# mLSTM outputs with tokens as rows, and three later places in the global order of the delta rule

## The chip, the cores and the metric

The kernel runs on one core of one Trainium2 chip. The time is the device time of one execution in microseconds (us). Three executions of the kernel before took 3790.86, 3784.46 and 3788.64 us: the median is 3788.64. One more execution was profiled; it took 3786.46 us, and the span of its instructions is 3784.6 us.

## The reference, cut to what matters

The program computes a transformer block (two attentions and a product-key retrieval of experts), and behind it two more layers: a gated delta rule (GDN) with a feed-forward part, and an mLSTM with a feed-forward part. All is float32. The change touches the delta rule's order of work and the mLSTM's output. For every head the mLSTM computes, in chunks of 64 tokens,

```python
num = s_inter[..., None] * einsum('bhck,bhkv->bhcv', q_c, c_mat) + einsum('bhij,bhjv->bhiv', w_intra, v_c)
den = s_inter * einsum('bhck,bhk->bhc', q_c, n_vec) + sum(w_intra, axis=-1)
h_c = num / maximum(abs(den), exp(-m_row))[..., None]
...
hs = rms_norm(hs, w_norm.reshape(MLSTM_HEADS, MLSTM_DV)) * sigmoid(o)
return hs.reshape(b, t, MLSTM_V_DIM) @ w_out
```

`num` has 128 columns for each token, `den` is one number for each token, and the norm is a mean of squares over the 128 columns. The kernel leaves out the running maximum, so that the bound under `den` is 1. Up to rounding, `rms_norm(num/d)` is `num` times the inverse root of `mean(num^2) + eps*d^2` with `d = max(|den|, 1)`: one factor for each token.

## The kernel before, in words

The kernel is written as one list of steps (`ORDER`), which a recording layer fills: `do(kind, ...)` appends a step, and each engine then runs through the list and issues what it has to do for each step. So every engine (PE for matmuls, DVE, ACT, POOL, and the SP queue for DMAs) keeps to one global order and waits on semaphores. The list comes from generators that `merge` interleaves: every stream has a number of steps as its weight, and the one with the least share of its weight done gives the next step. `yield 2` in a stream thus means that about two of its steps of other streams' work come in between; a weight below a stream's real number of steps lets its end lag behind the other streams.

Dense products are split in three (`Xh,wh`, `Xl,wh`, `Xh,wl`): weights arrive by DMA as `raw`, ACT rounds them to `wh`, DVE makes the rest `wl`, and PE runs three instructions per 128 rows of weights. PSUM has eight banks: three (ring `PD`) for dense products, five (ring `PA`) for all else; a ring hands out its buffers in the order in which they were given back.

**Delta rule.** Eight pairs of heads, `p` = 0 to 7, over ten stages `t`. In stage `t` the dense products of pair `t` are merged with `levels_gdn(t-1)`, which inverts the triangular matrix of each chunk (pair products `qk,xr`, the turned keys `cst,xr`, own blocks on DVE with the reductions `own`, the matmul `tb,cst`, then three levels), and with `scan_gdn(t-2)`, the recurrence over nine chunks (`vd,tb`, `dd,vn`, `vn,ke`, then `st,qk` of the next chunk, which needs the state `st` that DVE copies or updates). In stage 0 `gates_gdn` makes the gates' rows.

**mLSTM.** Four pairs of heads over five stages. In stage `t` the dense products of pair `t` (`dense_ml`, of pair `t-1` for the output gate `z`, and the output product of pair `t-2`) are merged with `chains(t)`: first `out_ml(t-2)`, then `chain_ml(t-1)`. The chain holds two heads of 64 tokens as 128 rows. Per chunk `c` it adds to the state (`ml_state`: `bv,ke` and, for the sums, `ones,ke`, 128 columns each) and makes the outputs (`ml_scan`: `dd,bv` and `ec,st` for `num`, `dd,ones` and `ec,st` again for `den`). The outputs have the 128 value columns as partitions and tokens as columns, so `den` is made 128 times over, by a stationary matrix of ones. ACT copies `num` to `vd` and takes `|den|`; per group of three chunks DVE bounds it (`ml_div`), ACT inverts it by logarithm and exponent, DVE multiplies (`ml_times`), ACT squares (`ro<-vd`), PE sums the squares over partitions by a matmul with ones (`ro,ones`, 384 columns), ACT makes the inverse root over 384 columns, POOL multiplies by `z`, DVE gates (`ml_gate`), and ACT and DVE split the result into `ogh` and `ogl`, which feed the output product.

In the names of the rows, `bank` is a PSUM bank, `cst` a constant (the identity in transposes), `H` the residual stream, `X` its norm. `bank<-dd,bv` names the operands of one matmul. A source-level matmul in plain float32 is two instructions of PE; those of the dense products are one each. Line 108 (111 for transposes), 129, 135 and 145 are the helpers through which all steps go, so tiles tell more than lines.

Of the kernel before, what the change touches and what calls it, by code (L numbers as in the profile page):

```python
# [9 lines left out]
ALU = mybir.AluOpType  # L10
# [42 lines left out]
              x_in0="gj0", x_in2="gj1", lq="fs0", nd="fs1", x_in1="spill0", x_in3="spill1", ab="eq", abf="eq", cand="eq", if_f="eq", picked="eq", top_c="eq")  # L53

# [302 lines left out]
def build(nc, X, out, scratch, scratch2, scratch3):  # L357
    ctx = ExitStack()
    with ctx:
# [1136 lines left out]
        def dense_gdn(t):  # L1496
# [38 lines left out]
            for p, ns in ((t, (0, 1, 2, 3)), (t - 2, (4, 5))):  # L1535
# [7 lines left out]
                for n in ns:  # L1543
# [5 lines left out]
                    for hf, (a, b) in enumerate(HALVES):  # L1549
# [46 lines left out]
        def levels_gdn(p):  # L1596
            TB.take(p), KE.take(p)
            if p == 0:
                yield 6
# [35 lines left out]
            yield 2  # L1635
# [160 lines left out]
        ST1 = Ring([alloc("st", 256) for _ in range(3)])  # L1796
        RO1 = Ring([alloc("ro", 384) for _ in range(2)])
# [8 lines left out]
        EC1, DD1, BV1, KE1 = (Ring([alloc(n, 9, 128) for _ in range(2)], given=gates_done) for n in ("ec", "dd", "bv", "ke"))  # L1806
        DEN1 = Ring([alloc("den", 9, 128)], given=gates_done)
# [6 lines left out]
        top[0] = ml_end  # L1814
# [84 lines left out]
        def divided(p, g):  # L1899

            do("ml_times", p, g)
            if g < 2:
                ml_squares(p, g)

        def ml_squares(p, g):
            key = ("mout", p, g)
            RO1.take(key)
            squares_ahead(key, RO1.at[key], RO1.before[key], three(flat_pair(VD1.at[p]), g), 1.0 / 128, ("mnum", p, g))

        def out_ml(p):  # L1910
            def inverse(g):
                do("rms_inv", ("mout", p, g))
                do("times_z", ("mout", p, g))

            def gate(g):
                do("ml_gate", p, g)
                RO1.give(("mout", p, g), ("mog", p, g, 1))
# [6 lines left out]
            inverse(1)  # L1924
            DEN1.give(p, ("mnum", p, 2))
            yield 2
            gate(0)
            ml_squares(p, 2)
            yield 1
            gate(1)  # L1930
            sums_now(("mout", p, 2))
            yield 1
            inverse(2)
            yield 2
            gate(2)
            yield 1
# [5 lines left out]
            VD1.give(p, ("mog", p, 2, 1))  # L1942
            ZM.give(p, ("mogl", p, 1))

        def chain_ml(p):
            EC1.take(p), DD1.take(p), BV1.take(p), KE1.take(p), DEN1.take(p)
# [25 lines left out]
            for c in range(9):  # L1972
# [3 lines left out]
                PA.take(("mo", p, c))  # L1976
                do("ml_scan", p, c)
                PA.give(("mo", p, c), ("mden", p, c))
# [3 lines left out]
                if c in (3, 6, 8):  # L1982
                    do("ml_div", p, (c + 1) // 3 - 1)
                if c in (4, 7):
                    divided(p, c // 3 - 1)
                if p == 3 and c in (6, 7):
                    g = c - 6
                    sums_now(("mout", 3, g))
                    do("rms_inv", ("mout", 3, g))
                    do("times_z", ("mout", 3, g))  # L1990
                if p == 3 and c in (7, 8):
                    g = c - 7
                    do("ml_gate", 3, g)
                    RO1.give(("mout", 3, g), ("mog", 3, g, 1))
# [20 lines left out]
        divided(3, 2)  # L2015
        ml_squares(3, 2)

        def last_third():
            yield
            yield  # L2020
            yield
            sums_now(("mout", 3, 2))
            do("rms_inv", ("mout", 3, 2))
            do("times_z", ("mout", 3, 2))
            yield
            yield
            do("ml_gate", 3, 2)
# [5 lines left out]
        ROOM[1] = room_at, more_room(("up1", "down1"), 1, 3, (("mo", 3, 8), ("msn", 3, 7), ("mnum", 3, 2)), room_at)  # L2033
# [4 lines left out]
        ENGINES = ("pe", "dv", "ac", "po")  # L2038

# [22 lines left out]
        def pe_program(pe):  # L2062
# [316 lines left out]
            def ml_state(p, c):  # L2379
# [4 lines left out]
                pe.mm(ps[:, 0:128], KE1.at[p][:, c, :], BV1.at[p][:, c, :])  # L2384
                pe.mm(ps[:, 128:256], KE1.at[p][:, c, :], ONES).then_inc("msn", p, c)

            def ml_scan(p, c):
                g = c // 3
                ps = PS[clear(pe, PA, ("mo", p, c))]
# [5 lines left out]
                bv, dd, ec = BV1.at[p][:, c, :], DD1.at[p][:, c, :], EC1.at[p][:, c, :]  # L2395
# [1415 lines left out]
```

## Time and profile before

| | |
|---|---|
| three runs | 3784.46, 3788.64, 3790.86 us |
| profiled execution | 3786.46 us, its span 3784.6 us |
| PE, matmuls | 3556.2 us busy, 94% of the span |
| PE, weight loads beside them | 3248.6 us |
| DVE | 2403.0 us, 63% |
| ACT | 1594.9 us, 42% |
| POOL | 714.7 us, 19% |
| mean granted clock of TensorE | 0.973 of full speed |

The delta rule stands at about 1846 to 2706 us of the span, the first feed-forward part behind it to 3091, the mLSTM at 3091 to 3435, the last feed-forward part to the end. A PE that is 94% busy is read by stretches: where a stretch is full, work taken off PE shortens it; where PE waits, the row with the wait names who released it. The busy time of one PE instruction holds its way through the array, which overlaps with the next; what an instruction costs in a full stretch is the distance from one weight load's start to the next one's.

### The profile page before, as it was taken

The numbers are of one execution on the slowest core, as the hardware profiler recorded it, in microseconds if no ns is written. First come the engines' busy times: TensorE is split into PE (matmuls) and PEld (weight loads), VectorE is DVE, ScalarE is ACT, GpSimd is POOL, SyncE is SP. The second block draws the span as 40 slices with busy tenths as digits, with TensorE's granted clock in tenths as the row PEclk, the third lists the DMA queues.
The fourth block names the chain that finished last, engine by engine and source line by source line (L and its number), as shares of the span: only waits on it lengthen the run. The fifth ranks groups of instructions, "written<-read, shape, count | busy, mean of one in ns | idle before, by whom it ended". The sixth has DMA issues, their size and how long they took to land. (4 is left out here: it accounts for less than half of the span.)

```text
span 3784.6 us, 56145 instructions
## 1 busy us (share of the span) xinstructions
PE 3556.2 (94%) x22389; PEld 3248.6 (86%) x22389; DVE 2403.0 (63%) x4760; ACT 1594.9 (42%) x2949; POOL 714.7 (19%) x586
## 2 busy tenths in 40 slices
PE   8999999999999999999879899998899999989999
PEld 6777878999898999999778788887799999977888
DVE  6664349997768888888766677665643433455342
ACT  5555334337863333333444444443432335454231
POOL 0000004775443333333111111111000001110000
PEclk9999999999999999999889999998999999999999
DMA  3122224777889898999221222221232212212231
GB/s 123 62 67 73 89 84 136 243 238 245 266 291 342 312 354 314 339 325 339 91 75 53 63 66 65 63 61 34 69 95 90 90 46 66 64 56 79 94 100 67
DMA packets 232580, 541.98 MB, mean 143 GB/s; under 512 B 18792, under 2 KB 120936, under 8 KB 232320
## 3 DMA queue, kind: packets, MB, share of 16 engines
q1 hardware_dynamic: 128848, 355.38, 28.7%
q0 software_dynamic: 37440, 136.33, 10.1%
q10 hardware_dynamic: 66032, 46.68, 3.9%
q8 instruction: 178, 2.92, 0.3%
q14 instruction: 82, 0.67, 0.1%
HBM read 492.08 MB, written 46.25 MB: 142 GB/s over the span
## 5 line engine op out<-in xcount | busy, mean ns | idle before, releaser
L108 PE MATMUL bank<-Xh,wh 128*128 128x384 f32 (+3 forms) x3424 | 1166.3, 341 | 43.9 <-DVE Xl L135 21.5
L108 PE MATMUL bank<-Xl,wh 128*128 128x384 f32 (+3 forms) x3424 | 1110.9, 324 | 0.0
L108 PE MATMUL bank<-Xh,wl 128*128 128x384 f32 (+3 forms) x3424 | 1110.8, 324 | 0.0
L129 ACT ACTIVATE wh<-raw 128x1024 fp32r<-128x1024 f32 (+1 forms) x632 | 587.9, 953 | 656.2 <-PE bank L108 566.9
L135 DVE TENSOR_TENSOR wl<-raw,wh 128x1024 fp32r<-128x1024 f32 (+1 forms) x539 | 576.7, 1088 | 408.0 <-ACT wh L129 404.2
L108 PEld LDWEIGHTS bank<-Xh,wh 128*128 128x128 f32 x3424 | 659.8, 193 | 122.0 <-issue 67.9
L108 PEld LDWEIGHTS bank<-Xh,wl 128*128 128x128 f32 x3424 | 658.4, 192 | 29.5
L108 PEld LDWEIGHTS bank<-Xl,wh 128*128 128x128 f32 x3424 | 660.0, 193 | 26.7 <-issue 0.8
L135 DVE TENSOR_TENSOR H<-H,bank 128x272 f32<-128x272 f32 (+3 forms) x379 | 181.6, 483 | 332.3 <-PE bank L108 330.7
L108 PE MATMUL bank<-aah,wh 128*128 128x384 f32 x1024 | 349.7, 341 | 16.3 <-DVE wl L135 13.4
L108 PE MATMUL bank<-aal,wh 128*128 128x384 f32 x1024 | 346.7, 339 | 0.0
L108 PE MATMUL bank<-aah,wl 128*128 128x384 f32 x1024 | 343.0, 335 | 0.0
L135 POOL TENSOR_TENSOR wl<-raw,wh 128x1024 fp32r<-128x1024 f32 x93 | 230.6, 2481 | 484.5 <-ACT wh L129 484.3
L108 PE MATMUL bank<-fh,wh 128*128 128x256 f32 (+2 forms) x784 | 247.7, 316 | 0.0
L108 PE MATMUL bank<-fh,wl 128*128 128x256 f32 (+2 forms) x784 | 247.4, 316 | 0.0
L108 PE MATMUL bank<-fl,wh 128*128 128x256 f32 (+2 forms) x784 | 247.4, 316 | 0.0
L108 PEld LDWEIGHTS bank<-aah,wh 128*128 128x128 f32 x1024 | 192.5, 188 | 27.2 <-DVE wl L135 15.2
L185 POOL DMA_INDIRECT row<-in_v_rows,idx x128 | 157.2, 1228 | 270.9 <-DVE acc L145 241.0
L108 PEld LDWEIGHTS bank<-aah,wl 128*128 128x128 f32 x1024 | 194.0, 189 | 0.0
L108 PEld LDWEIGHTS bank<-aal,wh 128*128 128x128 f32 x1024 | 193.8, 189 | 0.0
L185 POOL DMA_INDIRECT row<-in_u_rows,idx x128 | 152.2, 1189 | 208.5 <-DVE row L181 188.4
L181 DVE SCALAR_TENSOR_TENSOR row<-row,xt 128x1024 f32<-128x1024 f32 x128 | 173.0, 1358 | 12.1 <-DMA row<-in_u_rows,idx 12.1
(351 smaller groups left out, 5713.4 us busy)
## 6 DMA issues: line engine op xcount, KB each, us to landing
raw<-in_u SPq DMA_DIRECT2D x128, 512.0 KB, 4.2
raw<-in_v SPq DMA_DIRECT2D x128, 512.0 KB, 5.2
raw<-in_up SPq DMA_DIRECT2D x64, 512.0 KB, 3.6
raw<-in_down SPq DMA_DIRECT2D x64, 512.0 KB, 3.5
scratch<-gb ACTq DMA_DIRECT2D x12, 2048.0 KB, 11.2
gj<-scratch SPq DMA_DIRECT2D x32, 768.0 KB, 8.3
raw<-in_w_gdn SPq DMA_DIRECT2D x48, 512.0 KB, 3.6
raw<-in_w_att SPq DMA_DIRECT2D x36, 512.0 KB, 3.5
```

The lines of the kernel that those rows point to most:

```text
L108: return Issued(self, self.q and self.q.matmul(out, l, r, start=start, stop=stop), 1)
L129: return Issued(self, self.q.activation(out, in_, func, **kw), 1)
L135: return Issued(self, self.q and self.q.tensor_tensor(out, a, b, op), 1)
L181: return Issued(self, self.q and self.q.scalar_tensor_tensor(out=out, in0=a, scalar=1.0, in1=b, op0=ALU.mult, op1=ALU.mult, accum_out=tota ...
L185: return Issued(self, self.q and self.q.indirect_dma_start(out, None, in_, bass.IndirectOffsetOnAxis(ap=rows, axis=0)), 16)
```

## The change

In the mLSTM the operands of the scan change places, so that tokens are the rows of the result and the 128 value columns its columns. `bv` gets a 129th column of ones (width 132), so that the state and the scan carry `den` as a 129th column: one matmul for the state, two for the scan (one in chunk 0). Three chunks share one PSUM bank, which is held until its rows are scaled. `ml_stats` takes `|den|` of three chunks (128x3), three squares with a running sum on ACT, and three small steps on DVE; `ml_rows` makes the inverse root on 128x3 (ACT) and scales the rows out of PSUM (DVE); `ml_turn` turns them back by three PE transposes per group, and DVE gates out of PSUM. `ml_div`, `ml_times`, `ml_gate`, the sums `ro,ones` and POOL's product with `z` are gone from the mLSTM.

```diff
             def ml_state(p, c):
-                pe.mm(ps[:, 0:128], KE1.at[p][:, c, :], BV1.at[p][:, c, :])
-                pe.mm(ps[:, 128:256], KE1.at[p][:, c, :], ONES).then_inc("msn", p, c)
+                pe.mm(ps[:, 0:129], KE1.at[p][:, c, :], BV1.at[p][:, c, 0:129]).then_inc("msn", p, c)
...
             def ml_scan(p, c):
-                for x, o in ((bv, 0), (ONES, 128)):
-                    i = pe.mm(ps[:, o:o + 128], x, dd, True, c == 0)
-                    if c:
-                        i = pe.mm(ps[:, o:o + 128], ST1.at[p, c][:, o:o + 128], ec, False, True)
+                o = ps[:, 132 * n:132 * n + 129]
+                i = pe.mm(o, DD1.at[p][:, c, :], BV1.at[p][:, c, 0:129], True, c == 0)
+                if c:
+                    i = pe.mm(o, EC1.at[p][:, c, :], ST1.at[p, c][:, 0:129], False, True)
...
+            def ml_turn(p, g):                                   # PE
+                ps = PS[clear(pe, PA, ("mt", p, g))]
+                pe.wait_ge("mrow", p, g)
+                for n in range(3):
+                    i = pe.tr(ps[:, n * 128:(n + 1) * 128], flat_pair(VD1.at[p])[:, 3 * g + n, :], IDENT)
...
+            def ml_rows(p, g):                                   # DVE
+                dv.wait_ge("mrinv1", p, g)
+                dv.tt(three(flat_pair(VD1.at[p]), g), mo3(p, g)[:, :, 0:128],
+                      MS1[:, 3 * g:3 * g + 3].unsqueeze(2).to_broadcast([128, 3, 128]), ALU.mult).then_inc("mrow", p, g)
...
+            def ml_stats(p, g):                                  # ACT
+                ac.act(DE1[:, 3 * g:3 * g + 3], mo3(p, g)[:, :, 128], ACT.Abs).then_inc("mden", p, g)
+                for n in range(3):
+                    i = ac.act(SQ1[:, n, :], mo3(p, g)[:, n, 0:128], ACT.Square, scale=math.sqrt(1.0 / 128),
+                               accum=MS1[:, 3 * g + n:3 * g + n + 1])
...
+            def ml_rows(p, g):                                   # ACT
+                ac.act(m, m, ACT.Ln).then_inc("mlnr", p, g)
+                ac.act(m, m, ACT.Exp, scale=-0.5).then_inc("mrinv1", p, g)
...
         def out_ml(p):
-            divided(p, 2)
-            sums_now(("mout", p, 0))
-            sums_now(("mout", p, 1))
+            rows_done(p, 2)
             yield 1
-            inverse(0)
...
+            turn_gate(p, 0)
+            yield 1
+            turn_gate(p, 1)
             yield 2
+            turn_gate(p, 2)
             yield 2
```

In the delta rule numbers of the order change: the first squares of the queries and keys, the start of the levels, the step behind `own_spread`, and three weights.

```diff
-                                after(8 + late, lambda p=p, n=n: l2_squares(p, n))
+                                after(12 + late, lambda p=p, n=n: l2_squares(p, n))
...
         def levels_gdn(p):
-            if p == 0:
-                yield 6
+            yield 12 if p == 0 else 2
...
-            yield 2
+            yield 3
...
-                streams.append((gates_gdn(), 22))
+                streams.append((gates_gdn(), 19))
-                streams.append((levels_gdn(t - 1), 34 + 6 * (t == 1)))
+                streams.append((levels_gdn(t - 1), 34 + 3 * (t == 1)))
-                streams.append((scans(t), 8 * (t > 2) + 26 * (t < 10)))
+                streams.append((scans(t), 7 * (t > 2) + 26 * (t < 10)))
```

On PE, one chunk of the mLSTM's scan between dense products stood so before (`dd` weights within the chunk, `ec` the decayed queries, `st` the state, `bv` the values):

```order
L108 MATMUL bank<-Xl_68,wh_56 128x256
L108 MATMUL bank<-Xh_67,wl_57 128x256
L108 MATMUL bank<-dd_290,bv_292 128x128
L108 MATMUL bank<-ec_288,st_277 128x128
L108 MATMUL bank<-dd_290,ones_61 128x128
L108 MATMUL bank<-ec_288,st_277 128x128
L108 MATMUL bank<-Xh_67,wh_56 128x256
```

The same place in the changed kernel:

```order
L111 MATMUL bank<-Xh_67,wh_52 128x256
L111 MATMUL bank<-Xl_68,wh_52 128x256
L111 MATMUL bank<-Xh_67,wl_53 128x256
L111 MATMUL bank<-bv_293,dd_291 128x129
L111 MATMUL bank<-st_278,ec_289 128x129
L111 MATMUL bank<-Xh_67,wh_52 128x256
```

Four matmuls of 128 columns became two of 129, with the operands exchanged; the dense products around them are the same.

On ACT, at the end of the chain of the mLSTM's pair 2, where the next stage's output work begins (`den` the bounded denominators, `wh` rounded weights, `ro` the squares and inverse roots, `z` the output gate), there stood before:

```order
L129 ACTIVATE vd_271<-bank 128x128
L129 ACTIVATE den_296<-bank 128x128
L129 ACTIVATE wh_52<-raw_51 128x512 x2
L129 ACTIVATE wh_54<-raw_49 128x1024
L129 ACTIVATE den_296<-den_296 128x384 x2
L129 ACTIVATE ro_279<-bank,eps_62 128x384
L129 ACTIVATE ro_279<-ro_279 128x384
L129 ACTIVATE ro_280<-bank,eps_62 128x384
L129 ACTIVATE ro_280<-ro_280 128x384
L129 ACTIVATE ro_279<-vd_271 128x384
```

And in the changed kernel (`de` is `|den|`, `ms` the mean squares):

```order
L132 ACTIVATE de_281<-bank 128x3
L132 ACTIVATE ro_279,ms_280<-bank 128x128 x3
L132 ACTIVATE wh_52<-raw_51 128x512 x2
L132 ACTIVATE wh_54<-raw_49 128x1024
L132 ACTIVATE ms_280<-ms_280 128x3 x2
L126 ACT_TABLE_LOAD
L132 ACTIVATE z_273<-bank 128x256
```

The third group's squares no longer stand behind two groups' inverse roots and a gate; they read PSUM as soon as chunk 8 is there. Over the program ACT has 97 table loads in place of 93.

On DVE, in the delta rule around the first state of pair 2's scan (`st<-bank`, the copy that PE's `st,qk` waits for; `bb` and `dd` belong to the levels of pair 3, `own` are the reductions of its own blocks, `z` is the gate of pair 1), the rows before:

```order
L135 TENSOR_TENSOR bb_221<-bank,dd_233 128x384
L135 TENSOR_TENSOR bb_221<-sq_69,bb_221 128x384
L135 TENSOR_TENSOR dd_233<-bank,dd_233 128x384
L145 SCALAR_TENSOR_TENSOR z_203<-vd_201,cols_59,ro_218 128x192 x2
L145 SCALAR_TENSOR_TENSOR z_203<-vd_201,cols_59,ro_219 128x192 x2
L135 TENSOR_TENSOR wl_57<-raw_50,wh_56 128x512 x2
L141 TENSOR_SCALAR yc_207<-xc_206,cols_59 128x528
L155 TENSOR_REDUCE own_216<-tb_235 128x24
L145 SCALAR_TENSOR_TENSOR z_203<-vd_201,cols_59,ro_220 128x192 x2
L145 SCALAR_TENSOR_TENSOR yc_207<-xc_206,cols_59,yc_207 128x528 x3
L155 TENSOR_REDUCE own_216<-tb_235 128x24 x2
L152 COPY st_213<-bank 128x128 x2
```

And in the changed kernel:

```order
L138 TENSOR_TENSOR wl_57<-raw_50,wh_56 128x512 x2
L144 TENSOR_SCALAR yc_207<-xc_206,cols_59 128x528
L138 TENSOR_TENSOR bb_221<-bank,dd_233 128x384
L138 TENSOR_TENSOR bb_221<-sq_69,bb_221 128x384
L138 TENSOR_TENSOR dd_233<-bank,dd_233 128x384
L148 SCALAR_TENSOR_TENSOR yc_207<-xc_206,cols_59,yc_207 128x528
L148 SCALAR_TENSOR_TENSOR z_203<-vd_201,cols_59,ro_220 128x192 x2
L148 SCALAR_TENSOR_TENSOR yc_207<-xc_206,cols_59,yc_207 128x528 x2
L158 TENSOR_REDUCE own_216<-tb_235 128x24
L155 COPY st_213<-bank 128x128 x2
L158 TENSOR_REDUCE own_216<-tb_235 128x24
```

Two of the three reductions moved behind the copy of the state, and the gates and weight splits stand between the groups of `bb` and `dd` where they stood behind all of them.

## Rows read from the trace of the kernel before

**Rows 1.** The page's first part, PE: busy us (share of span), instructions.

```profile
PE 3556.2 (94%) x22389; PEld 3248.6 (86%) x22389; DVE 2403.0 (63%) x4760; ACT 1594.9 (42%) x2949; POOL 714.7 (19%) x586
```

**Rows 2.** Stretches, mLSTM: us, busy PE, PEld, DVE, ACT, POOL; clock, DMA.

```profile
3170.00:3180.00 10.00, 10.00 (x87) 10.00 (x87) 2.87 (x6) 2.94 (x11) 0.00 (x0) 1.00 0.18 54
...
3340.00:3350.00 10.00, 9.68 (x47) 8.39 (x47) 2.86 (x6) 7.99 (x11) 1.22 (x3) 0.69 0.00 0
```

**Rows 3.** Timeline, mLSTM, PE and its weight loads: start, us, instruction.

```profile
3234.71 0.19 PEld L108 LDWEIGHTS bank<-Xh,wl 128*128 128x128 f32 x1
3234.83 0.31 PEld L108 LDWEIGHTS bank<-dd,bv 128*128 128x128 f32 x2
3235.06 0.30 PEld L108 LDWEIGHTS bank<-dd,ones 128*128 128x128 f32 x2
3235.28 0.19 PEld L108 LDWEIGHTS bank<-Xh,wh 128*128 128x128 f32 x1
...
3228.36 0.36 PEld L111 LDWEIGHTS bank<-cst,vd 128*128 128x128 f32 x3
3228.69 0.36 PEld L111 LDWEIGHTS bank<-cst,kd 128*128 128x128 f32 x3
...
3213.09 0.62 PEld L108 LDWEIGHTS bank<-cum,cst 8*128 8x128 f32 x4
3213.93 0.19 PEld L108 LDWEIGHTS bank<-Xh,wh 128*128 128x128 f32 x1 [0.23 <-DVE wl L135]
...
3195.11 1.46 PE L108 MATMUL bank<-ro,ones 128*128 128x384 f32 x4
3196.11 0.58 PE L108 MATMUL bank<-Xh,wh 128*128 128x272 f32 x1
```

**Rows 4.** Waits of PE, 3130 to 3386 us: us in total, times, longest.

```profile
PE bank L108 <- ACT ro L129: 10.5, 4, 4.5
```

**Rows 5.** Timeline, mLSTM, PE after a wait: [idle before <-releaser].

```profile
3340.32 1.62 PE L108 MATMUL bank<-ro,ones 128*128 128x384 f32 x2 [4.49 <-ACT ro L129]
...
3384.47 0.89 PE L108 MATMUL bank<-ro,ones 128*128 128x384 f32 x2 [1.28 <-ACT ro L129]
...
3392.49 0.55 PE L108 MATMUL bank<-ogh,wh 128*128 128x256 f32 x1 [5.89 <-DVE ogl L135]
```

**Rows 6.** Groups by shape: xcount | busy us, mean ns | idle before.

```profile
L129 ACT ACTIVATE den<-bank 128x128 f32<-128x128 f32 x36 | 9.8, 272 | 0.0
...
L129 ACT ACTIVATION_READ_ACCUMULATOR s<-s,sc 128x1 f32 x96 | 18.3, 190 | 0.0
...
L129 ACT ACTIVATE lb<-lb 128x36 f32<-128x36 f32 x1 | 0.2, 233 | 0.0
...
L135 DVE TENSOR_TENSOR vd<-vd,den 128x384 f32<-128x384 f32 x12 | 6.7, 555 | 9.5 <-ACT den L129 9.5
```

**Rows 7.** Timeline, ACT, a table load and its neighbours.

```profile
3339.65 0.53 ACT L129 ACTIVATE ro<-vd 128x384 f32<-128x384 f32 x1 [1.11 <-DVE z L145]
3340.19 1.28 ACT L129 ACT_TABLE_LOAD   x1
3341.49 0.38 ACT L129 ACTIVATE z<-bank 128x256 f32<-128x256 f32 x1
```

**Rows 8.** Waits of PE in the delta rule: us in total, times, longest.

```profile
PE bank L108 <- DVE st L152: 23.9, 6, 6.4
PE bank L108 <- DVE rc L145: 20.7, 20, 2.2
PE bank L108 <- DVE ux L152: 11.5, 1, 11.5
```

**Rows 9.** Timeline, delta rule, DVE up to the state's copy, and PE.

```profile
2180.64 0.56 DVE L135 TENSOR_TENSOR bb<-sq,bb 128x384 f32<-128x384 f32 x1 [1.69 <-DMA sq<-scratch]
...
2188.57 1.57 DVE L155 TENSOR_REDUCE own<-tb 128x24 f32<-128x384 f32 x2
...
2190.68 0.44 PE L108 MATMUL bank<-st,qk 128*64 128x128 f32 x4 [3.41 <-DVE st L152]
```

More of the change, by code:

```diff
@@ L1795, in build @@
         OX1 = Ring([alloc2("og", 2, 528)])
-        ST1 = Ring([alloc("st", 256) for _ in range(3)])
-        RO1 = Ring([alloc("ro", 384) for _ in range(2)])
+        ST1 = Ring([alloc("st", 132) for _ in range(3)])
+        SQ1, MS1, DE1 = alloc("ro", 3, 128), alloc("ms", 9), alloc("de", 9)
         work = top[0]
@@ L1805, in build @@
         gates_done = (("mdup", 2, 1),)
-        EC1, DD1, BV1, KE1 = (Ring([alloc(n, 9, 128) for _ in range(2)], given=gates_done) for n in ("ec", "dd", "bv", "ke"))
-        DEN1 = Ring([alloc("den", 9, 128)], given=gates_done)
+        EC1, DD1, BV1, KE1 = (Ring([alloc(n, 9, w) for _ in range(2)], given=gates_done) for n, w in (
+            ("ec", 128), ("dd", 128), ("bv", 132), ("ke", 128)))
         ml_end = top[0]
@@ L1813, in build @@
         OX1.place(3, (last_h, last_l), ("mo", 2, 8))
-        top[0] = ml_end
+        top[0] = max(ml_end, end)
         XQ3 = Ring([r.rearrange("p a b c -> p (a b c)")[:, i:i + 272] for r in QD1.bufs for i in (0, 272)],
@@ L1897, in dense_ml, with rows_done, turn_gate @@
                 OX1.give(p, ("dense", g))
[L1899 to L1908, printed above, removed]
-        def out_ml(p):
[L1911 to L1917, printed above, removed]
-            divided(p, 2)
-            sums_now(("mout", p, 0))
-            sums_now(("mout", p, 1))
+        def rows_done(p, g):
+            do("ml_rows", p, g)
+            PA.give(("mo", p, g), ("mrow", p, g))
+        def turn_gate(p, g):
+            PA.take(("mt", p, g))
+            do("ml_turn", p, g)
+            PA.give(("mt", p, g), ("mog", p, g, 1))
+        def out_ml(p):
+            rows_done(p, 2)
             yield 1
-            inverse(0)
-            inverse(1)
-            DEN1.give(p, ("mnum", p, 2))
+            turn_gate(p, 0)
+            yield 1
+            turn_gate(p, 1)
             yield 2
[L1927 to L1933, printed above, removed]
+            turn_gate(p, 2)
             yield 2
-            gate(2)
-            yield 1
             OX1.take(p)
@@ L1941, in out_ml @@
             out1_ready.add(p)
-            VD1.give(p, ("mog", p, 2, 1))
+            VD1.give(p, ("mtr", p, 2))
             ZM.give(p, ("mogl", p, 1))
         def chain_ml(p):
-            EC1.take(p), DD1.take(p), BV1.take(p), KE1.take(p), DEN1.take(p)
+            EC1.take(p), DD1.take(p), BV1.take(p), KE1.take(p)
             for g in range(3):
@@ L1975, in chain_ml @@
                     yield 1
-                PA.take(("mo", p, c))
+                if c % 3 == 0:
+                    PA.take(("mo", p, c // 3))
                 do("ml_scan", p, c)
-                PA.give(("mo", p, c), ("mden", p, c))
                 if c:
@@ L1981, in chain_ml @@
                 yield 1
[L1982 to L1994, printed above, removed]
+                if c in (3, 6):
+                    rows_done(p, c // 3 - 1)
+                if c % 3 == 2:
+                    do("ml_stats", p, c // 3)
+                if p == 3 and c in (5, 8):
+                    turn_gate(3, c // 3 - 1)
             if p == 3:
@@ L2038, in build, with mo3 @@
         ENGINES = ("pe", "dv", "ac", "po")
+        def mo3(p, g):
+            return PS[PA.at["mo", p, g]][:, 0:396].rearrange("p (c x) -> p c x", c=3)
         def program(e, steps):
@@ L3044, in dv_program @@
                 gdn_split=gdn_split, gw_split=gw_split, gw_bias=gw_bias, ml_if=ml_if, ml_softplus=ml_softplus, ml_logf=ml_logf,
-                ml_decay=ml_decay, ml_pairs=ml_pairs, ml_state=ml_state, ml_div=ml_div, ml_times=ml_times, ml_gate=ml_gate,
+                ml_decay=ml_decay, ml_pairs=ml_pairs, ml_state=ml_state, ml_stats=ml_stats, ml_rows=ml_rows, ml_turn=ml_turn,
                 ml_split=ml_split))
```

82 lines of the change are left out of this document (40 added, 42 removed).

## The prediction

> **What bounds the kernel now.** The page's first part comes first: PE is 94% busy, the next engine, DVE, 63% [rows 1]. A whole-span share does not say where a saving counts, so the next view is the table of stretches. In the middle of an mLSTM stage PE is busy 10.00 of 10.00 us at full clock, with DVE and ACT under 3 us each [rows 2]: there its own work is the bound. The third view is the waits of PE, which tells what bounds the borders between stages: in the mLSTM nearly all of its waiting is for the squares `ro`, 10.5 us in four waits [rows 4]. The longest, 4.49 us, is followed by a stretch in which the granted clock is 0.69 and PE does 47 matmuls where it does 87 in a full one [rows 5, 2]. In the delta rule the waits are many: for the first copy of the state (`st`, 23.9 us in six), for the scan's residue `rc` (20.7 us in twenty), and once 11.5 us at the own blocks of pair 0 [rows 8]. There DVE's queue is the bound: the state's copy stands behind the levels' work and a wait for a DMA [rows 9].
>
> **Part 1, the matmuls of the mLSTM.** The price of a matmul in a full stretch is the distance of weight loads. Two instructions (one float32 matmul of 128 columns) take from 3234.83 to 3235.06 and from 3235.06 to 3235.28: 0.225 us for each matmul. A dense instruction takes 0.12 us (3234.71 to 3234.83), and three transposes 0.33 us, so one is 0.11 us [rows 3]. Two sums over 384 columns take 1.00 us to the next product's start (3195.11 to 3196.11), and that product itself, whose weights came late, stands for 0.58 us; I take 0.64 us for a sum, between 0.50 and 0.79 [rows 3].
>
> Per pair of heads there were 8 x 2 matmuls for the state and 9 x 2 + 8 x 2 for the scan, 50 in all, and 3 sums: 50 x 0.225 + 3 x 0.64 = 13.2 us. Now there are 8 + 9 + 8 = 25 matmuls of 129 columns and 9 transposes. What 129 columns cost no row shows. The lower end is 0.225 us, the row of 128. The upper end is the next wider float32 matmul, 192 columns: two of them take 0.84 us (3213.09 to 3213.93), so 0.42 us each [rows 3]. One column more is far nearer to the lower end: I take 0.227. Then 25 x 0.227 + 9 x 0.11 = 6.7 us, and the saving is 6.5 us for a pair, **26 us** for four. With the upper end it is 26 - 100 x 0.193 = 7 us. All of it is on the path where PE is full [rows 2], and pair 3's stage is full for most of its scan too.
>
> The Trainium skill (TensorE: Matmul & The Clock Gate, "Back-to-back issue gap") has about 81 ns for a matmul of 128 columns in a stream of weight loads and matmuls; by that a float32 matmul of two instructions would be 0.16 us and the whole saving near 20 us. The rows above have 0.11 us for one instruction, and the sum goes by them.
>
> **Part 2, the borders.** Three of the four waits for `ro` stand at the beginnings of stages 2, 3 and 4, where PE has the sum of the third group and this one waits for two groups' inverse roots and a gate, since its buffer is freed by that gate. The fourth, 1.28 us, is in pair 3's own stage [rows 5]. The sum is gone, and PE next waits for the scaled rows of group 2 at the third `ml_turn`. From chunk 8 on, the new chain is: `|den|` 0.27, three squares of 0.27 with 0.19 for reading the sum, a table load 1.28, two small ACT steps of at most 0.23, and DVE's scaling 0.56 [rows 6, 7]. That is 0.27 + 1.38 + 1.28 + 0.46 + 0.56 = 3.95 us, with the hand-overs some 4.5, and up to 1.5 us more where a weight split stands ahead. PE has 54 dense instructions and six transposes in between, by the order: 54 x 0.12 + 0.66 = 7.1 us. So I count the three waits as gone: **-9.2 us** (10.5 - 1.28). With them goes the low clock behind the longest: a mean of 0.69 over 10 us is 6.2 us at half clock, **-3.1 us** [rows 2]. Both come back in part if ACT is late.
>
> **Part 3, the last pair.** There is nothing left to merge with, so the chain itself is the path: PE waits 5.89 us for `ogl` of the first half [rows 5]. On ACT two weight splits and two inversions stood ahead of the split into `ogh`; now the split stands directly behind the squares. I expect a wait of about 3 us (gates, two copies, two differences), and 1 us less at the second half, where POOL's product is gone: **-3.9 us**.
>
> **Part 4, what is added.** `ml_rows` waits on DVE for ACT's inverse root, with weight splits, the residual sums and the state queued behind it. In stages 1 to 3 the order has 24 dense instructions and three matmuls for a chunk, 24 x 0.12 + 3 x 0.227 = 3.6 us, about the chain without its last step (3.4 us); the state has a chunk of slack, so it costs nothing there. In the last stage a chunk has 12 dense instructions, 2.1 us, and two waits of some 1.6 us stand ahead of the residual sums whose three banks PE needs: together with the fourth wait of part 2 that has gone, **+2 us**; its ends are 0 and +8 (four chains laid bare). Four more table loads of 1.28 us lie on ACT [rows 7], which is busy for 3 to 8 of 10 us in the stretches shown [rows 2] and loses 132 activations of 128 to 384 columns for 74 shorter ones, by the order: nothing. The Trainium skill (ScalarE: Activation LUTs, "What ACT_TABLE_LOAD costs") adds a drain of about 1.38 us to every switch; here the activation ahead ends at 3340.18, the load runs from 3340.19 to 3341.47, and the next begins at 3341.49, so the trace shows none. With it the four would be 10.6 us of ACT's time. POOL's 24 products and DVE's half of the state are off the path.
>
> **Part 5, the delta rule's order.** Nothing is added or removed; queues change. The levels start two steps later, so their pair products move 21 to 25 dense instructions nearer to the first `st,qk` (0.12 us each: up to 3 us less time for DVE), while two of three reductions (1.57 us for two), the DMA wait of 1.69 us and a part of DVE's lateness leave the way to the copy [rows 9]. By that queue the wait of 3.41 us falls by about 1.5. Five pairs: -7.5 us. The reductions now stand nearer to `tb,cst`, which stood without a wait: +0.6 us each, +3. Pair 0's 11.5 us [rows 8] shrinks by the 38 instructions that `tb,cst` now stands later, -4.5 us; but pair 0's last two levels stand as 24 matmuls in a row with no dense product between, each waiting for DVE: +3.5 us. Together **-5.5 us**. The ends, from the same rows: the three waits of rows 8 all gone (-56), or each of the scan's 72 steps a wait of the mean `rc` kind (+74). I take the queue's sum and a spread of 12 us around it.
>
> **The sum.** -26 - 9.2 - 3.1 - 3.9 + 2 - 5.5 = -45.7 us against the profiled 3786.5 us gives 3740.8. That execution stands 2.2 us under the median of the three runs, 3788.64; so against runs: **3743 us**.
>
> **The rivals.**
> - *The borders keep a wait.* For it: ACT is the busiest at the borders, and between the squares and the root stand two weight splits that wait for a free buffer of their own. Against: 7.1 us of PE's work in between. If each of four borders keeps 3 us, the clock stays low behind one, and wide columns cost 0.25 us: 12 + 3 + 2 = 17 less: 3760.
> - *The delta rule gains far more.* For it: 56 us in three kinds of wait that all hang on DVE's order. Against: DVE's work is the same, so a wait that goes at one place mostly comes back at the next. With half of these waits gone, 28 us in place of 5.5: 3720.
> - *The delta rule's order turns against PE*, the other side. The mechanism: with the reductions and convolutions now behind the state's copy, DVE meets `rc` late in every chunk. The place is the scan of all eight pairs, 72 steps; the price the mean wait for `rc` there is now, 20.7/20 = 1.04 us [rows 8]. At 72 x 1.04 = 75 us it outweighs the mLSTM's 40, and the time would be 3788.6 - 40 + 75 = 3823; it decides from 0.56 us a step. Against: twenty of these waits are there already and are in the time, and DVE is idle for a third of the span [rows 1].
> - *The change doesn't do what it says*: a matmul of 129 columns costs as one of 192. Then 19 us are missing: 3762; it falls to the first rival's time.
>
> **How the numbers follow.** The forecast has 0.60, the first rival and the fourth together 0.18, the richer delta rule 0.15, the one on the other side 0.07 (its milder forms included). Measurement tells 0.2% (7.6 us) from no change; faster by more than that means under 3781, where all but the rival on the other side and the tail of the first lie: 0.92. The same: 0.04, slower: 0.04. The range reaches from the richer delta rule, 3718, to a little over the first and the fourth, 3770.
>
> **What would show it.** In the changed profile: PE's instructions in the mLSTM with `bv,dd` 128x129 at the distance of 0.23 us for a matmul (right) or 0.3 and more (wrong); no wait for `ro` in the mLSTM, and one under 1 us ahead of the third `cst,vd` of a border; the clock near 1.00 behind the border of stage 4; the mLSTM part about 40 us shorter. In the delta rule `st L152` below 18 us in total, the wait at pair 0's `tb,cst` near 7 us, a new wait of a few us at its last levels, and the part's length within 12 us of 5.5 less. The prediction is wrong if the mLSTM part is less than 30 us shorter, or if the delta rule moves by more than 20 us.

## The result, and the profile after

The changed kernel takes **3738.9 us** (median of four runs, 3736.6 to 3741.4), the kernel before 3789.1 us (four runs, 3784.5 to 3790.9). The ratio is 0.9867, with a 95% interval of 0.9855 to 0.9879. The prediction had 3743 us and a range of 3718 to 3770.

The first part of the page after answers to [rows 1]. PE is busy for 22 us less, and the span is 50 us shorter, so over half of the gain, 28 us, is time in which PE stood idle.

```profile
PE 3534.3 (95%) x22201; PEld 3232.7 (87%) x22201; DVE 2404.5 (64%) x4784; ACT 1572.7 (42%) x2931; POOL 706.5 (19%) x562
```

Where the 50 us went is read from PE's timeline, between the same instructions in both traces: the first dense product behind the wait for `Xl` that opens each part.

| part | before, us | after, us | difference |
|---|---|---|---|
| delta rule (1852.81 to 2719.04; 1852.08 to 2713.11) | 866.2 | 861.0 | -5.2 |
| ffn 0 | 372.6 | 371.3 | -1.3 |
| mLSTM (3091.67 to 3435.12; 3084.41 to 3385.26) | 343.5 | 300.9 | **-42.6** |

**The mLSTM** did nearly what was forecast (-40.2). Of the 42.6 us, PE's busy time there fell by 26.8 (309.9 to 283.1) and its idle time by 15.8. Weight loads of PE in a full stretch, which answer to [rows 3] (start, us, instruction):

```profile
3219.40 0.19 PEld L111 LDWEIGHTS bank<-Xh,wl 128*128 128x128 f32 x1
3219.52 0.30 PEld L111 LDWEIGHTS bank<-bv,dd 128*128 128x128 f32 x2
3219.74 0.30 PEld L111 LDWEIGHTS bank<-st,ec 128*128 128x128 f32 x2
3219.97 0.19 PEld L111 LDWEIGHTS bank<-Xh,wh 128*128 128x128 f32 x1
```

From `bv,dd` to `st,ec` is 0.22 us and on to the next product 0.23: a matmul of 129 columns stands as long as one of 128 did. The waits of PE in the mLSTM part after, in us, times, longest, answer to [rows 4]; those of 10.5 us for `ro` are gone:

```profile
PE bank L111 <- DVE H L138: 5.8, 6, 1.7
PE bank L111 <- DVE wl L138: 3.4, 2, 2.0
...
PE bank L111 <- DVE ogl L138: 1.0, 1, 1.0
PE bank L114 <- DVE vd L138: 0.4, 1, 0.4
```

**The delta rule** has the forecast length and not the forecast inside. The waits of PE in it, which answer to [rows 8]:

```profile
PE bank L111 <- ACT vn L132: 25.8, 8, 6.5
PE bank L111 <- DVE st L148: 22.0, 6, 4.3
PE bank L111 <- DVE rc L148: 17.0, 18, 1.3
...
PE bank L111 <- DVE ux L155: 4.8, 1, 4.8
```

The first copy of the state (`st` at the copy's line) took 23.9 us in six [rows 8] and is down to 0.6. In its place stand `vn`, ACT's copy of the scan's first values (7.6 us before), and `st` at L148, which is DVE's later update of the state (8.3 us before). PE's timeline of one middle period, from the own blocks of one pair to those of the next, shows both:

```profile
2181.73 1.01 PE L111 MATMUL bank<-tb,cst 128*128 128x504 f32 x2
...
2195.97 0.69 PE L111 MATMUL bank<-st,qk 128*64 128x128 f32 x4 [4.25 <-DVE st L148]
...
2268.92 0.76 PE L111 MATMUL bank<-dd,vn 128*128 128x128 f32 x2 [4.56 <-ACT vn L132]
...
2280.76 1.01 PE L111 MATMUL bank<-tb,cst 128*128 128x504 f32 x2
```

Such a period is 99.0 us. Before it was 94.6 in the mean (2097.78 to 2476.40, four periods, 378.6 us), now four take 396.1 us: **17.5 us lost**. The way from pair 0's own blocks to pair 2's shrank from 157.5 to 143.6 us, and the end behind pair 7's from 152.8 to 145.0. The -5.2 us is what is left of these. It is small beside the spread of single traces, but it shows twice: e8 below, whose delta rule is that of the changed kernel, has 860.9 us, and two more traces with the order of before have 865.8 (e1) and 871.5 (e9).

Each long wait also costs clock. Stretches of 4 us about the first one (us, busy PE, PEld, DVE, ACT, POOL; granted clock, DMA):

```profile
2189.00:2193.00 4.00, 2.71 (x22) 2.31 (x21) 3.96 (x4) 3.88 (x7) 4.00 (x4) 1.00 0.26 34
2193.00:2197.00 4.00, 1.03 (x6) 0.74 (x7) 3.71 (x7) 0.74 (x2) 1.74 (x2) 0.61 0.57 175
2197.00:2201.00 4.00, 4.00 (x21) 4.00 (x21) 1.06 (x3) 0.68 (x2) 0.00 (x0) 0.54 0.07 21
2201.00:2205.00 4.00, 4.00 (x35) 3.50 (x34) 1.36 (x4) 1.89 (x4) 0.00 (x0) 1.00 0.00 0
```

Behind the wait PE does 21 matmuls in 4 us where it does 35 in the next 4: the granted clock is at the lower level, 1.2 GHz, for most of the 8 us from 2193 to 2201. The mean clock of each of these four periods is 0.95; the four before had 0.97, 0.99, 0.97 and 0.95.

What makes `vn` late is on ACT (the first timeline below), and what makes `st` late is on DVE (the second) beside POOL (the third):

```profile
2268.22 0.40 ACT L132 ACTIVATE xc<-bank 128x272 f32<-128x272 f32 x1 [5.20 <-DVE yc L148]
2268.51 0.27 ACT L132 ACTIVATE vn<-bank 128x128 f32<-128x128 f32 x1
```

```profile
2176.51 1.28 DVE L138 TENSOR_TENSOR wl<-raw,wh 128x512 fp32r<-128x512 f32 x2
...
2188.35 2.67 DVE L138 TENSOR_TENSOR wl<-raw,wh 128x512 fp32r<-128x512 f32 x2
2190.94 4.36 DVE L148 SCALAR_TENSOR_TENSOR yc<-xc,cols,yc 128x528 f32<-128x528 f32 x3
2195.22 0.59 DVE L148 SCALAR_TENSOR_TENSOR st<-st,lb,bank 128x128 f32<-128x128 f32 x2
```

```profile
2187.25 3.22 POOL L138 TENSOR_TENSOR tb<-ux,cst 128x384 f32<-128x384 f32 x3 [20.80 <-DVE ux L138]
2190.43 4.31 POOL L138 TENSOR_TENSOR qe<-qk,qe 128x384 f32<-128x384 f32 x3
```

ACT works in order. `xc` takes the next convolution's input into the one buffer there is and so waits for DVE's convolution `yc` of the input before; `vn` stands right behind it and is late with it. Before, `vn` stood ahead of that `xc`. On DVE the same split `wl` takes 1.28 us at 2176 and 2.67 at 2188, where POOL works beside it. These are readings of one trace; the experiments test them.

### The profile page after: what moved, and what is told of

Same layout as the page of the kernel before. It is cut to its first block and busy times, and to the rows that moved or that the text cites. A ratio compares the mean times of both kernels' runs of the same rounds, so it can differ in the third digit from the quotient of the medians.

```text
span 3734.8 us, 55766 instructions
## 1 busy us (share of the span) xinstructions
PE 3534.3 (95%) x22201; PEld 3232.7 (87%) x22201; DVE 2404.5 (64%) x4784; ACT 1572.7 (42%) x2931; POOL 706.5 (19%) x562
```

## Experiments

The delta rule's part and the four middle periods (pairs 2 to 6) of every run that changes its order, from each run's trace; times are medians of four runs.

| run | time, us | delta rule, us | middle periods, us |
|---|---|---|---|
| before | 3789.1 | 866.2 | 94.5, 94.9, 93.7, 95.6 |
| after | 3738.9 | 861.0 | 99.1, 99.0, 99.0, 99.0 |
| e1 mLSTM alone | 3743.2 | 865.8 | 95.9, 94.5, 94.2, 94.1 |
| e2 levels back | 3729.9 | 848.5 | 92.8, 95.0, 92.9, 94.7 |
| e3 squares back | 3742.4 | 866.0 | 98.3, 99.0, 99.0, 99.0 |
| e5 scans back | 3737.8 | 864.5 | 98.3, 98.7, 98.9, 99.0 |
| e6 levels and scans back | 3730.1 | 853.5 | 93.3, 92.5, 94.2, 93.4 |
| e7 sums behind the copy | 3740.1 | 862.5 | 96.4, 94.6, 95.6, 95.5 |
| e10 after, queries later | 3719.5 | 844.6 | 96.8, 95.3, 95.3, 94.9 |
| e11 all three moved | 3735.9 | 860.6 | 93.4, 95.2, 95.0, 93.0 |
| e12 e10, convolution earlier | 3709.6 | 833.5 | 93.5, 93.9, 94.6, 91.9 |

**e1, the mLSTM's change alone.** All six numbers of the delta rule's order as before (in short, the changed numbers on one line, those of before on the next):

```
-  after(12 + late, ...l2_squares)   yield 12 if p == 0 else 2   yield 3   19   34 + 3 * (t == 1)    7 * (t > 2)
+  after(8 + late, ...l2_squares)    yield 6 only for p == 0     yield 2   22   34 + 6 * (t == 1)   8 * (t > 2)
```

> The changed kernel with all six numbers of the delta rule's order put back (first squares at 8, levels 6 steps late for pair 0 alone, own_turned after 2 steps, gates 22, levels' weight 34 + 6, scans' weight 8): the mLSTM's change alone. Theory A, the two halves add: the mLSTM part is shorter by 42.6 us as in the changed kernel (300.9 us), the delta rule lasts 866 us as before, the time is 3744 to 3747 us. Rival B, some of the delta rule's gain is owed to something else, the time of the whole moves with the mLSTM alone: 3738 to 3741 us.

3743.2 us (3737.8 to 3744.0), the mLSTM part 299.1, the delta rule 865.8: the halves add, as theory A has it, with the time 0.8 us under its range. But the 4.3 us that the new order brings are near the noise: the runs of the two kernels overlap, and e9 below, whose delta rule is word for word that of before, measured 871.5 us in that part.

**e8, the matmuls back.** In the changed kernel, ahead of each matmul of 129 columns the same one again:

```
+  pe.mm(ps[:, 0:129], KE1.at[p][:, c, :], BV1.at[p][:, c, 0:129])         # ml_state
+  for _ in range(2 if c else 1): pe.mm(o, DD1.at[p][:, c, :], BV1.at[p][:, c, 0:129])   # ml_scan
```

> The changed kernel with every matmul of the mLSTM's state and scan that writes 129 columns issued once more ahead of itself into the same columns, which the real one then overwrites: 25 more for a pair of heads, 100 in all, the number that the change took out (it took 25 for a pair). Theory H, PE is the bound there and a matmul costs the distance of its weight loads, 0.225 us: 100 x 0.225 = 22.5 us more in the mLSTM part, of which at most 3 us hide in the waits at its end: the part 320 to 324 us in place of 300.9, the time 3758 to 3763 us. Rival I, a matmul into columns just written, or 129 columns, cost more (0.42 us, as 192 columns): +42 us; or part of the matmuls hides in waits of PE: +10 us.

The mLSTM part of that kernel, as one stretch:

```profile
3086.90:3408.00 321.10, 303.31 (x2398) 292.54 (x2399) 151.45 (x344) 152.35 (x389) 33.30 (x42) 0.96 0.19 60
```

321.1 us in place of 300.9, and 3758.9 us in place of 3738.9. Without the added matmuls the mLSTM part took 300.9 us in e3 too, and 299.0 to 299.2 in eight other runs, so a hundred matmuls cost 20 to 22 us, 0.20 to 0.22 each: PE is the bound there, and theory H holds. Against the changed kernel two things are smaller in e8 and hide a part of the cost: PE's wait for `H` (4.6 us in place of 5.8), and the low clock behind the border of stage 4, which e8 does not have (1.00 in place of 0.83 over 10 us).

**e9, a third buffer in the kernel before.**

```
-  RO1 = Ring([alloc("ro", 384) for _ in range(2)])
+  RO1 = Ring([alloc("ro", 384) for _ in range(3)])
```

> The kernel before with three buffers ro in place of two in the mLSTM, nothing else. Theory J, as the prediction has it: the waits for ro at the borders (4.5 us at the longest, 10.5 in four) are there because the third group's squares wait for the buffer that a gate gives back; with a third one they go, and the low clock behind the longest: the mLSTM part 334 to 338 us in place of 343.5, the time 3779 to 3784 us. Rival K: on ACT the inverse roots of two groups stand ahead of the third group's squares in the order itself, so a buffer more frees nothing: waits for ro of 9 to 10.5 us, the time 3786 to 3791 us.

3787.4 us (ratio 0.9996, 0.9985 to 1.0007); the mLSTM part 343.0, and the wait is still there:

```profile
PE bank L108 <- ACT ro L129: 8.7, 4, 3.3
```

Rival K holds in the main, with 0.3 us less of waiting than it said. The buffer alone freed 1.8 us of 10.5: at the border of stage 4 the third group's squares no longer wait 1.11 us for the gate [rows 7], but start at 3342.31, right behind the second group's root, which starts at 3341.88, and PE still waits 3.27 us there. What is left fits ACT's order, with two groups' inversions ahead of the third group's squares; no run moved these inversions alone.

**e2, e3 and e5, one number of the order back at a time.**

```
e2  -  yield 12 if p == 0 else 2            +  if p == 0: yield 12
e3  -  after(12 + late, ...l2_squares)      +  after(8 + late, ...l2_squares)
e5  -  (scans(t), 7 * (t > 2) + ...)        +  (scans(t), 8 * (t > 2) + ...)
```

> The changed kernel without the two steps that the levels of pairs 1 to 7 start later (pair 0 keeps its 12). Theory A, that one number makes the four middle periods 4.3 us longer each, since it puts DVE's products of the levels ahead of the convolution that ACT's next xc waits for, with vn behind it: the periods between the own blocks of pairs 2 to 6 fall from 99.0 to about 94.7 us, the wait of PE for vn from 25.8 us in eight to under 8 us, the time from 3739 to 3720 to 3725 us. Rival B, the long periods come from the weight of the scans, the squares or the turned blocks, and the two steps only shift the phase: periods stay at 99, the time within 3 us of 3739.

> The changed kernel with the first squares at step 8 in place of 12. Theory A (the levels' two steps make the periods long): periods stay near 99 us, the time 3736 to 3742 us. Rival C, the later squares hold the convolution's buffers and ACT's order, and with them vn: the wait of PE for vn falls to under 8 us, periods to 95 us, the time to 3720 to 3726 us.

> The changed kernel with the scans' weight at 8 + 26 in place of 7 + 26. Theory A: in the order the state's update of chunk 2 then stands behind one convolution step in place of three, so the wait of PE for st at chunk 3 (4.3 us in the middle periods) falls to about 2 us, the wait for vn (4.6 us) stays: periods near 97 us, the time 3729 to 3735 us. Rival D, DVE is late at that place whatever stands first: periods stay at 99, the time 3736 to 3742 us.

e2: the periods came down to 93.9 us in the mean and the delta rule by 12.5 us in the trace; that execution is the fastest of its four (3723.2 us), and by the medians the levels' two steps cost 9.1 us, less than theory A's 14 to 19. But theory A had the mechanism wrong: `vn` stayed (28.9 us in nine), and `st` at L148 fell from 22.0 to 11.3 us. e3: periods stayed, the squares are not the cause; with the other new numbers the later squares gain 5 us in the trace, nearly all of it ahead of pair 0's own blocks (93.0 us from the part's start in place of 87.0), and 3.5 us by the medians, where the runs overlap. e5: `vn` was gone, since ACT's order had it ahead of `xc` again, and `st` fell to 9.8 us as expected, yet the periods stayed at 99: waits of 2.1 us for `ke` (now behind `xc` on ACT) and 3.1 for `rc` came one after the other, and the mean clock of three of the four periods was 0.93. Rival D had the periods and the time, but its reason, a late `st`, was gone; no theory had these two waits.

**e6, both numbers back.** The edits of e2 and e5 together.

> The changed kernel with two numbers back at once: no late start of the levels for pairs 1 to 7, and the scans' weight at 8 + 26. Theory E: each of the two long waits of a middle period has its own cause. The wait for vn comes where ACT's order has the next xc (which waits some 5 us for DVE's convolution) ahead of vn, and the scans' weight of 7 puts it there; the wait for st at chunk 3 comes where DVE's update stands behind a split and three convolution steps that run beside POOL's products, and the late levels put it there. With both back the waits for vn fall from 25.8 us in eight to under 8 us and no wait for st after the first chunk is over 2 us; what is left is the first copy's wait of about 3.5 us with one low clock behind it, so periods are 93 to 95 us, as with one number back: the time 3722 to 3730 us. Rival F, the waits add up independently of the clock: 4.5 us less in each of five periods than with the levels alone (3729.9 us): 3705 to 3710 us.

`vn` is down to 4.0 us in four, and the first copy's wait is back as it was before the change (23.6 us in six, [rows 8] has 23.9), so a period has one long wait in place of two. With either number alone that copy's wait stays small (3.5 us in e2, 0.9 in e5). Theory E holds, the time at its edge; e2 has one long wait as well, for `vn`, and nearly the same time.

**e7, the reductions behind the copy.** As e6, and for pairs 1 to 7:

```
   yield 1
-  do("own_sums", p, g)              # behind each keys_out
...
   yield 1
+  for g in range(3): do("own_sums", p, g)     # behind the last one
+  yield 1                                     # and own_turned after 2 steps
```

> As the run with both numbers back, and for pairs 1 to 7 the three reductions own_sums stand together one step behind the last keys_out (behind the first copy of the state on DVE), and own_turned again after 2 steps in place of 3. Theory E: then vn stands ahead of xc on ACT and the first copy directly behind the convolution on DVE, so neither long wait is left, and with them the stretches of low clock behind them: periods of 89 to 91 us, five to six of them 3 to 5 us shorter, the time 3700 to 3712 us. Rival G, DVE's work is the same and the wait comes back at rc or at the own blocks, with its low clock: periods 93 to 95 us, the time 3722 to 3730 us.

PE's timeline of a middle period, its two longest waits:

```profile
2191.06 0.79 PE L111 MATMUL bank<-rc,tb 128*128 128x128 f32 x2 [2.70 <-DVE rc L148]
...
2208.96 0.44 PE L111 MATMUL bank<-st,qk 128*64 128x128 f32 x4 [2.53 <-DVE st L148]
```

3740.1 us: in the middle periods the first copy's wait fell to 1.2 to 1.5 us, and its time came back at `rc` and `st`. Rival G holds, and more than it said: the time is 10 us above its range.

**e10, POOL's products moved in time.** The changed kernel with one wait more in POOL's `queries`:

```
+  if p:
+      po.wait_ge("st", p - 1, 2, 1)
   po.wait_ge("qk", p, 0, 1)
```

> The changed kernel, with one wait more on POOL: the three products qe of pair p (needed only in the next period) stand behind DVE's state update of chunk 2 of pair p - 1. Nothing else is moved. In the middle periods of the changed kernel POOL's tb and qe run from 2187.25 to 2194.74, and beside them DVE's split wl takes 2.67 us for two (1.28 twelve us before) and its three convolution steps 4.36 us (2.36 elsewhere). Theory L, DVE runs at about half speed beside POOL's products: the three yc fall to 2.4 us, wl stays at 2.7 (it stands beside tb), the wait for st at chunk 3 falls from 4.25 to about 2.3 us, and with a shorter wait the low clock behind it (some 7 us at half clock) goes or shrinks: periods of 94 to 97 us in place of 99.0, the time 3724 to 3732 us. Rival M, the split and the convolution are slow there for another reason (operands, the buffer): yc x3 stays near 4.4 us, the wait at 4.25, the time within 3 us of 3739.

The timelines of DVE, POOL and PE at the same place of the period, and the stretches behind it:

```profile
2183.56 2.67 DVE L138 TENSOR_TENSOR wl<-raw,wh 128x512 fp32r<-128x512 f32 x2
2186.14 2.37 DVE L148 SCALAR_TENSOR_TENSOR yc<-xc,cols,yc 128x528 f32<-128x528 f32 x3
2188.43 0.60 DVE L148 SCALAR_TENSOR_TENSOR st<-st,lb,bank 128x128 f32<-128x128 f32 x2
```

```profile
2182.46 3.21 POOL L138 TENSOR_TENSOR tb<-ux,cst 128x384 f32<-128x384 f32 x3 [21.19 <-DVE ux L138]
2189.11 3.43 POOL L138 TENSOR_TENSOR qe<-qk,qe 128x384 f32<-128x384 f32 x3 [3.43 <-DVE st L148]
```

```profile
2189.17 0.44 PE L111 MATMUL bank<-st,qk 128*64 128x128 f32 x4 [2.25 <-DVE st L148]
```

```profile
2188.00:2192.00 4.00, 2.83 (x24) 2.69 (x25) 3.01 (x8) 1.59 (x5) 2.90 (x3) 1.00 0.52 182
2192.00:2196.00 4.00, 4.00 (x35) 3.49 (x34) 1.25 (x4) 1.79 (x4) 0.53 (x1) 1.00 0.10 28
```

**3719.5 us** (ratio to before 0.9823, 0.9807 to 0.9840), 19 us under the changed kernel for one added wait. The three convolution steps fell from 4.36 to 2.37 us, the two splits beside `tb` stayed at 2.67, the wait fell by 2.00 us and the low clock behind it went. Theory L holds in the rows of this period, and the time is 4 us under its range. The period gained 3.7 us: 2.0 is the wait, 0.9 is other idle time of PE, and 0.8 is PE's busy time for the same matmuls, which the clock had drawn out. The wait is 2.25 us at five places; behind three of them the clock stays at 1.00, behind the other two (2092.35, 2474.71) it falls to 0.53 and 0.51 in a stretch of 2 us.

**e11, e7 with two more moves.** The wait of e10, and the split of the pair before at chunks 1 and 2 in place of 0 and 1.

> The run with the sums behind the first copy (levels' two steps and scans' weight back, own_sums together behind the last keys_out, own_turned after 2), with two more moves against the two waits that it kept: POOL's qe behind the state update of chunk 2, and the split of the pair before at chunks 1 and 2 of the scan in place of 0 and 1 (on DVE its ogl stood ahead of rc and waited 1.25 us for ACT). Theory N, a wait of PE under some 2.5 us leaves the clock at full and one over it does not, so with the first copy's wait near 1.2, rc's at 1.3 in place of 2.7 and st's at chunk 3 near 1 in place of 2.53 the middle periods have no low clock: 89 to 92 us in place of 95.5, the time 3705 to 3722 us. Rival G as before, DVE's queue gives the time back at another place: periods 93 to 96 us, the time 3728 to 3740 us.

3735.9 us. The first copy's wait was 1.1 to 1.7 us in the middle periods; at chunk 3 of the scan a wait of 3.2 us for `rc` came, as the moved `ogl` stood ahead of it and POOL's `qe` ran beside two convolution steps and the scaling of `qk` (2.21 and 1.57 us, against 1.56 and 0.77 elsewhere). Rival G holds, in the periods and in the time.

**e12, the first convolution earlier.** e10, and

```
-  after(4 - tap + 3 * (n == 0), ...convolve)
+  after(4 - tap + 0 * (n == 0), ...convolve)
```

> The changed kernel with POOL's qe behind the state update of chunk 2, as in the run before, and the first of a pair's four convolutions (n = 0) three steps earlier (1 to 4 steps behind its input in place of 4 to 7). ACT's order is as it was, with xc ahead of vn; DVE now has the three steps of yc ahead of the third group's bb and dd and the third gate, some 2.2 us. Theory E: ACT's xc, which waits for that yc, and vn behind it are ready 2.2 us earlier; the wait for vn falls from 4.55 us to about 2.3 us in each middle period and the low clock behind it (6 to 7 us at half clock) goes: periods of 91 to 93 us in place of 95.3, the time 3697 to 3710 us. Rival G: the first copy of the state, now behind the third group's products and gate, or dd, is waited for in place of vn, with the same low clock: periods 95 us, the time 3715 to 3724 us.

PE's timeline, two periods:

```profile
2255.12 0.46 PE L111 MATMUL bank<-dd,vn 128*128 128x128 f32 x2 [2.06 <-ACT vn L132]
...
2349.11 0.77 PE L111 MATMUL bank<-dd,vn 128*128 128x128 f32 x2 [2.06 <-ACT vn L132]
```

**3709.6 us** (3707.3 to 3716.6; ratio to before 0.9798, 0.9782 to 0.9814), the best of all: 29 us under the changed kernel. ACT's `xc` waited 2.70 us for `yc` in place of 5.20 and `vn` went with it: theory E's cause is shown. The periods (93.5 in the mean) are above its 91 to 93, since the clock still fell behind the waits of 2 us in some places: 0.61 at 2256 to 2260 and 0.63 at 2348 to 2352.

## Why the prediction was right, and where it was wrong

The time was right by 4 us and inside the range. Step by step:

- **Part 1, matmuls (-26): right.** 129 columns stand 0.22 to 0.23 us, the lower end, and e8 gives 0.20 to 0.22 us for each of a hundred. With that price the term is 20 to 22 + 12 x 0.64 - 36 x 0.11 = 24 to 26 us. The upper end, 0.42 us, was misread: the 0.84 us of [rows 3] hold a wait of 0.23 us for `wl`, so two matmuls of 192 columns took at most 0.61.
- **Part 2, borders (-9.2): right in size, its cause right only in part.** The waits for `ro` are gone, with 0.44 us of a new one for `vd`. The prediction named two groups' inverse roots and a gate, "since its buffer is freed by that gate". The buffer is the lesser part by e9: a third one left 8.7 of 10.5 us, which fits the inverse roots ahead in ACT's order. The prediction needed only that the sum goes, so the number stood.
- **Part 2, clock (-3.1): half missed.** It was to be near 1.00 behind the border of stage 4. The stretch after that answers to the second of [rows 2]:

```profile
3310.00:3320.00 10.00, 10.00 (x63) 8.99 (x63) 4.27 (x7) 9.37 (x13) 4.40 (x5) 0.83 0.18 52
```

  A mean of 0.83 in place of 0.69 over 10 us is 1.4 us gained. In e8 the clock is 1.00 there, as forecast; the last section has more of it.
- **Part 3, the last pair (-3.9): mechanism right, mis-sized.** The wait for `ogl` was to be about 3 us and is 0.97; those for `ogl` fell from 7.2 to 1.0 in all, while `wl` rose from 2.0 to 3.4: -4.8.
- **Part 4 (+2):** 0.44 us; the chains were not laid bare.
- **Part 5, the delta rule (-5.5): the sum met by chance, its steady term failed.** The step is "the wait of 3.41 us falls by about 1.5. Five pairs: -7.5", with "+0.6 each, +3" for the reductions. The first copy's wait went whole (23.9 to 0.6) and two others of 4.25 and 4.55 us came in each middle period, at places the prediction didn't name: 17.5 us lost there. Pair 0's wait at its own blocks fell by 6.7 us (4.5 forecast) and its last levels wait 3.8 (3.5 forecast), but the early part and the end gained 22 us together. The "what would show it" list watched the sum and three places, and would have called this part right.

The rival in which the order turns against PE put the loss at `rc`, in 72 steps; `rc` fell from 20.7 to 17.0 us. The loss came in two places a period. What was not seen in the trace before: that ACT, an engine busy 42% [rows 1], passes DVE's lateness on to PE through its order (`xc` ahead of `vn`), and that POOL's `tb` and `qe` slow DVE wherever the order puts them beside splits and convolutions. Before the change they stood elsewhere: the three convolution steps took 2.36 to 2.37 us in each of the middle periods.

The second has a rule in the Trainium skill (SBUF — State Buffer, "Who interferes with whom"): a VectorE (DVE) instruction with two inputs in SBUF contends with a GpSimd (POOL) instruction that reads SBUF, for ports that the two share, while one with at most one input there, outside the two-port modes, does not. The trace agrees: beside POOL the splits take 2.67 in place of 1.28 us and three convolution steps 4.36 in place of 2.37; in e10, `rc` (one input in PSUM) and `ta` (one input) keep 0.35 and 1.03 us for two beside `qe`, and `qe` itself falls from 4.31 to 3.43 us. The first convolution step (`yc<-xc,cols`, one tensor as input) takes 0.93 us beside `tb` and 0.50 without POOL; whether it runs in a two-port mode, no run shows.

The other runs tell in part which number brought the early part's 14 us and the end's 8. With the squares back (e3) the two stretches stay at 143.4 and 145.1 us, so the squares have no share. With the scans' weight back (e5) they are 143.4 and 151.1, with the levels' steps back (e2) 149.3 and 150.5, with both (e6) 151.5 and 152.0: the end needs both numbers, and the early part owes 6 to 8 us to the levels' steps. So by e2 the two steps cost 20.6 us in the middle periods and gain 11 us in these two stretches. Open: what the rest of the early part belongs to, and whether a second buffer `xc` would free `vn`, which no run tried.

## What to carry to other kernels

When a change moves work on in-order engines, list for each long wait of the critical engine what stands directly ahead of its releaser in that queue, before and after: here the place of three POOL products beside DVE's convolution steps, and of one convolution for which an ACT copy was held up, was worth 29 us, more than half of what the whole change brought. A saving in removed instructions of the bound engine is safe to forecast from the distance of its instructions (here 0.20 to 0.23 us each); a saving from an order is not, until the new neighbours have been read. A sum that comes out right is no proof of its terms: check the stretches one by one.

## What the runs showed of the hardware

- DVE's slowdown beside POOL is no wait in the profile: it shows only as a longer busy time of the same instruction (1.28 and 2.67 us for two splits of one shape), so a table of means hides it.
- The same wait left the clock at 1.00 at one place and lowered it at another, even in one run: of the five waits of 2.25 us for `st` in e10, three have 1.00 behind them and two have not, and 2.25 us for `st` at 2185.33 of e12 has a mean of 0.65 from 2184 to 2188. Theory N of e11, a fixed bound near 2.5 us, does not stand.
- The clock can fall while PE has no wait. In the changed kernel, at the border of stage 4, PE is busy all of the time and the clock goes down behind products that use 8 of 128 rows (PE's timeline, then two stretches of 2 us):

```profile
3309.57 0.91 PE L111 MATMUL bank<-cum,cst 8*128 8x192 f32 x4
3311.31 0.91 PE L111 MATMUL bank<-cum,cst 8*128 8x192 f32 x4
3312.70 0.98 PE L111 MATMUL bank<-cum,cst 8*128 8x192 f32 x4
```

```profile
3312.00:3314.00 2.00, 2.00 (x11) 1.42 (x10) 0.56 (x1) 1.97 (x4) 1.03 (x2) 0.85 0.00 0
3314.00:3316.00 2.00, 2.00 (x11) 2.00 (x11) 1.03 (x1) 1.98 (x2) 0.78 (x1) 0.50 0.00 0
```

The last wait ahead of it was the 0.44 us for `vd` at 3306.64. The clock falls at this place in nine other runs too. But in e8 the same three products stand behind the same wait of 0.44 us, and the clock is 1.00 over the 10 us; and at the three earlier borders of every run, where these products stand farther apart (2.1 to 2.5 us in place of 1.4 to 1.7), they leave it at 1.00. So the narrow products alone are not the reason, and what is stays open.
